# Second mixer: four bc projections taken from x before its norm is applied, dt fifth, and the normalisation moved to GpSimd

### What is the reference?

```python
def rms_norm_2(x, g):
    xf = x.astype(jnp.float32)
    y = xf * lax.rsqrt(jnp.mean(xf * xf, axis=-1, keepdims=True) + EPS)
    return (y * g.astype(jnp.float32)).astype(x.dtype)

# a second layer, in short
x = x + 0.5 * swiglu(rms_norm_2(x, ln_ffn1), ffn1_w13, ffn1_w2)
xm = rms_norm_2(x, ln_mix)
z, xbc, dt_raw, cq, ckv, kr, gates = split_cols(xm @ w_in, IN_SPLIT_SIZES)
# xbc: 2048 columns xs, then 4 x 128 columns b and 4 x 128 columns c ("bc")
xbc = jax.nn.silu(causal_depthwise_conv(xbc, conv_w, conv_b))      # 4 taps
dt = jax.nn.softplus(dt_raw + dt_bias)                             # 32 heads
...                                    # chunked scan, latent attention, merge, output
x = x + merged @ w_o
x = x + 0.5 * swiglu(rms_norm_2(x, ln_ffn2), ffn2_w13, ffn2_w2)
```

### What was edited?

The steps of the mixer now begin with bc 0 to 3, then dt, then bc 4 to 7; the weights are loaded in the order that fits. Beside each output tile of the feed-forward block, ScalarE and VectorE cut halves of x times its norm weight, without the root, into a buffer of their own (`raw_halves`), and ScalarE writes the same product whole into `xm`; the squares go to another tile. The four first projections take these halves, and the reciprocal root (one number for each token) is multiplied onto their results by VectorE, on the way out of PSUM into the convolution's pad; the convolution's base is then made from the pad by ScalarE. GpSimd multiplies `xm` by the reciprocal root in place, tile by tile; dt and all later projections use that, and its halves are cut two tiles for each of the four first steps.

```diff
+RAW = 4
-MIX_STEPS = ([("dt", 0)] + [("bc", j) for j in range(2 * SSD_GROUPS)] + [("xs", j) for j in range(KX)]
+MIX_STEPS = ([("bc", j) for j in range(RAW)] + [("dt", 0)] + [("bc", j) for j in range(RAW, 2 * SSD_GROUPS)]
+             + [("xs", j) for j in range(KX)]
...
+_DT = 3 * KF * KD // TILES
+ORDER_2 = [*range(_DT), *range(_DT + 1, _DT + 1 + RAW), _DT]
...
@@ gpsimd
+        pool.wait_ge(sem["rstd_ready"], norm_of["mix"] + 1)
+        for k in range(KD):
+            pool.tensor_tensor(xm[:, k, :], xm[:, k, :], rstd[:, :], ALU.mult).then_inc(sem["xm_ready"], 1)
@@ tensor
-        norm_part("mix", 1, KD - 1)
+        def first_raw(k):
+            if k == KD - 1:
+                norm_part("mix", 1, KD - 1)
+            x_halves(1)(k)
...
                 project_tok(g, lambda k, t: xm[:, k, t * P:(t + 1) * P], KD, SSD_HEADS,
-                            lambda k: pe.wait_ge(sem["xm_ready"], k + 1))
+                            lambda k: pe.wait_ge(sem["xm_ready"], KD + k + 1))
...
-                project_halved(g, x_high, x_low, KD, x_halves(1) if (kind, j) == ("bc", 0) else None)
+                raw = kind == "bc" and j < RAW
+                project_halved(g, raw_high if raw else x_high, raw_low if raw else x_low, KD,
+                               {("bc", 0): first_raw, ("bc", RAW): x_halves(2)}.get((kind, j)))
@@ scalar
+        def raw_x(k):
+            evacuated(act, g_free, H_FFN1_OUT + k)
+            act.activation(T["mix_sq"][:, k, :], x[:, k, :], ACT.Square).then_inc(sem["sq_ready"], 1)
+            weighed_high(raw_high(k), k, "ln_mix")
+            act.activation(xm[:, k, :], x[:, k, :], ACT.Copy, scale=p2("ln_mix")[:, k:k + 1]
+                           ).then_inc(sem["xm_ready"], 1)
...
-        evacuated(act, g_free, H_FFN1_OUT + KD - 1)
-        square(KD - 1)
         act_halves.ahead(act, gn(("bc", 0)), 1)
+        raw_x(KD - 1)
         root(norm_of["mix"])
-        x_halves()
         for i, (kind, j) in enumerate(MIX_STEPS):
             g = gn((kind, j))
             act_halves.ahead(act, g)
+            if kind == "bc" and j < RAW:
+                for k in (2 * j, 2 * j + 1):
+                    x_half(k)
...
+                if n < RAW:
+                    evacuated(act, g_free, g)
+                    act.activation(T["conv"][:, n % 2, :], T["cpad"][:, n % 2, CONV - 1:], ACT.Identity,
+                                   bias=p2("conv_b")[:, n:n + 1], scale=p2("conv_w")[:, last:last + 1]
+                                   ).then_inc(sem["pads_then_base_ready"], 1)
@@ vector
+        def raw_x_low(j):
+            if j >= 1:
+                weighed_low((1 - opening) * KD + j - 1, raw_low(j - 1), raw_high(j - 1), j - 1, "ln_mix")
+        def normed_low(k):
+            dve.wait_ge(sem["x_high_ready"], (2 - opening) * KD + k + 1)
+            dve.tensor_tensor(x_low(k), xm[:, k, :], x_high(k).bitcast(F32), ALU.subtract
+                              ).then_inc(sem["x_low_ready"], 1)
...
+            if j < RAW:
+                g = gn(kind)
+                dve.wait_ge(g_full, g + 1)
+                dve.tensor_tensor(pad[:, CONV - 1:], G[:, g % GB, 0:S], rstd[:, :], ALU.mult
+                                  ).then_inc(g_free[g % GB], 1)
+                dve.wait_ge(sem["pads_then_base_ready"], 2 + j)
...
-        ffn(H_FFN1, H_FFN1_OUT, 0, None if opening else norm_of["ffn1"], lambda j: None)
-        norm_x(norm_of["mix"], "ln_mix", 1, gn(("bc", 0)))
+        ffn(H_FFN1, H_FFN1_OUT, 0, None if opening else norm_of["ffn1"], raw_x_low, gn(("bc", 0)))
+        raw_x_low(KD)
+        inverse_std(norm_of["mix"])
         for i, (kind, j) in enumerate(MIX_STEPS):
             g = gn((kind, j))
             dve_halves.ahead(dve, g)
+            if kind == "bc" and j < RAW:
+                normed_low(2 * j)
+                normed_low(2 * j + 1)
```

More of the change, by code:

```diff
@@ L1127, in scalar @@
                 if what == U0:
-                    act.wait_ge(sem["pads_ready"], 2)
+                    act.wait_ge(sem["pads_then_base_ready"], 2)
                 copy_out(g, upad[:, what - U0, PADW:PADW + S])
@@ L1394, in vector @@
             scale_of(0, 1, "norm_mix")
-        dve.memset(upad[:, :, 0:PADW], 0.0).then_inc(sem["pads_ready"], 1)
-        dve.memset(upad[:, :, PADW + S:], 0.0).then_inc(sem["pads_ready"], 1)
+        dve.memset(upad[:, :, 0:PADW], 0.0).then_inc(sem["pads_then_base_ready"], 1)
+        dve.memset(upad[:, :, PADW + S:], 0.0).then_inc(sem["pads_then_base_ready"], 1)
         halves_of.ahead(dve, g_in(K0), 1)
@@ L1764, in x_low, with raw_high, raw_low @@
         return T["x_low"][:, k, :]
+    def raw_high(k):
+        return T["raw_halves"][:, 0, k, :]
+    def raw_low(k):
+        return T["raw_halves"][:, 1, k, :]
     def f_high(k):
@@ L1814, in sync @@
             sp.dma_start(T["par"][1][:, 0:NPAR_2], T["par2"][1]).then_inc(nxt.sem["par_loaded"], 16)
-        load_weights(sp, T["stream2"], layer, CHUNKS_2, ring, w_loaded, sem["w_used"], place)
+        load_weights(sp, T["stream2"], layer, CHUNKS_2, ring, w_loaded, sem["w_used"], place, ORDER_2)
         if nxt:
@@ L1914, in norm_part @@
             pe.wait_ge(sem["sq_ready"], i * KD + k + 1)
-            mm = pe.matmul(NORM[:, 0:S], T["ones_d"][:, :], xm[:, k, :], start=(k == 0), stop=(k == KD - 1))
+            mm = pe.matmul(NORM[:, 0:S], T["ones_d"][:, :], T["mix_sq"][:, k, :], start=(k == 0), stop=(k == KD - 1))
             if k == KD - 1:
@@ L2147, in tensor @@
                     side[what](n)
-        ffn(H_FFN2, H_FFN2_OUT, 2, f_pair, ffn2_norm, lambda j: None)
+        ffn(H_FFN2, H_FFN2_OUT, 3, f_pair, ffn2_norm, lambda j: None)
     def scalar(act):
@@ L2164, in square, with x_half @@
             act.activation(xm[:, k, :], x[:, k, :], ACT.Square).then_inc(sem["sq_ready"], 1)
[L2166 to L2171, removed]
+        def x_half(k):
+            act.wait_ge(sem["xm_ready"], KD + k + 1)
+            act.activation(x_high(k), xm[:, k, :], ACT.Copy).then_inc(sem["x_high_ready"], 1)
         def weighed_high(out, k, weight):
@@ L2306, in mix_square @@
             else:
-                evacuated(act, g_free, H_FFN1_OUT + j - 1)
-                square(j - 1)
+                raw_x(j - 1)
         def next_x(k):
@@ L2360, in scalar @@
                 if n == 0:
-                    act.wait_ge(sem["pads_ready"], 1)
-                act.wait_ge(g_full, g + 1)
+                    act.wait_ge(sem["pads_then_base_ready"], 1)
                 last = n * CONV + CONV - 1
-                act.activation(T["conv"][:, n % 2, :], G[:, g % GB, 0:S], ACT.Identity,
-                               bias=p2("conv_b")[:, n:n + 1], scale=p2("conv_w")[:, last:last + 1])
-                copy_out(g, T["cpad"][:, n % 2, CONV - 1:])
+                if n < RAW:
[3 more added lines that the diff above has]
+                                   ).then_inc(sem["pads_then_base_ready"], 1)
+                else:
+                    act.wait_ge(g_full, g + 1)
+                    act.activation(T["conv"][:, n % 2, :], G[:, g % GB, 0:S], ACT.Identity,
+                                   bias=p2("conv_b")[:, n:n + 1], scale=p2("conv_w")[:, last:last + 1])
+                    copy_out(g, T["cpad"][:, n % 2, CONV - 1:])
             elif kind == "z":
@@ L2430, in weighed_low, with ffn @@
                                      ).then_inc(sem["x_low_ready"], 1)
[L2432 to L2447, removed]
+        def raw_x_low(j):
[5 more added lines that the diff above has]
+                              ).then_inc(sem["x_low_ready"], 1)
+        def ffn(g0, g_out, i, norm, beside_out, ahead_of=None):
             def low(j):
@@ L2486, in ffn @@
                 beside_out(j)
+                if ahead_of is not None and j == KD - 1:
+                    dve_halves.ahead(dve, ahead_of, 1)
                 dve.wait_ge(g_full, g + 1)
@@ L2532, in conv @@
             kind = ("bc", j) if j < 2 * SSD_GROUPS else ("xs", j - 2 * SSD_GROUPS)
+            pad, out = T["cpad"][:, j % 2, :], T["conv"][:, j % 2, :]
+            if j < RAW:
[4 more added lines that the diff above has]
+                dve.wait_ge(sem["pads_then_base_ready"], 2 + j)
             evacuated(dve, g_free, gn(kind))
@@ L2535, in conv @@
                 dve.wait_ge(sem["conv_done"], j - 1)
-            pad, out = T["cpad"][:, j % 2, :], T["conv"][:, j % 2, :]
             wj = p2("conv_w")[:, j * CONV:(j + 1) * CONV]
@@ L2692, in vector @@
                 "rotate": rotate, "unit": unit, "softmax": softmax}
-        dve.memset(T["cpad"][:, :, 0:CONV - 1], 0.0).then_inc(sem["pads_ready"], 1)
+        dve.memset(T["cpad"][:, :, 0:CONV - 1], 0.0).then_inc(sem["pads_then_base_ready"], 1)
         dve.wait_ge(sem["par_loaded"], 16)
@@ L2758, in vector @@
                 if j >= 1:
-                    weighed_low((2 - opening) * KD + j - 1, f_low(j - 1), f_high(j - 1), j - 1, "ln_ffn2")
```

(13 more changed lines are left out.)

### What does the profiler show before the change?

How to read it: one execution, slowest core, us unless ns; L and a number is a source line. 1 busy time by engine, 2 the same in 40 slices (tenths; PEclk the granted TensorE clock), 3 DMA queues, 4 the chain that set the end, 5 groups by cost and what they waited for, 6 DMA issues and landing times.

```text
span 3422.0 us, 48351 instructions
## 1 busy us (share of the span) xinstructions
PE 3171.6 (93%) x16906; PEld 2414.4 (71%) x16906; DVE 2466.2 (72%) x4760; ACT 1669.1 (49%) x3743; POOL 1188.4 (35%) x1311
## 2 busy tenths in 40 slices
PE   6999999987899899989878999999999999999999
PEld 6986444443389754444424889999888888999988
DVE  8886766666687667766666868767787868767676
ACT  4743333333365433333334546756554646756553
POOL 3326677777623367777773000101000000102000
PEclk8999999999999999999999999999999999999999
DMA  8789999999976899999997554444565554444465
GB/s 333 242 338 386 409 409 408 407 407 409 390 253 200 333 409 409 409 409 406 408 409 288 188 181 142 127 148 133 163 189 180 185 184 141 135 143 134 157 190 160
DMA packets 258286, 936.98 MB, mean 274 GB/s; under 512 B 29312, under 2 KB 30720, under 8 KB 257792
## 3 DMA queue, kind: packets, MB, share of 16 engines
q0 software_dynamic: 161280, 587.27, 43.6%
q1 hardware_dynamic: 96768, 346.62, 31.0%
HBM read 932.73 MB, written 1.05 MB: 273 GB/s over the span
## 4 chain that ended last, share of the span: by engine, by line
PE 58%; DMA 14%; DVE 13%; POOL 9%; issue 5%; ACT 2%; DVEq 0%; ACTq 0%; POOLq 0%
PE G L439 12%; POOL rows L610 8%; DMA rows<-in_expert_v_dram,expert 7%; PE G L375 7%; DMA rows<-in_expert_u_dram,expert 7%; PE G L377 7%; PE G L378 7%; PE G L441 6%; PE M L949 5%; DVE rows L1517 4%; PE G L738 4%; PE G L1871 1%; PE G L445 1%; DVE w_low L356 1%; DVE query L458 1%
## 5 line engine op out<-in xcount | busy, mean ns | idle before, releaser
L949 PE MATMUL M<-rows,diag 128*128 128x512 f32 x2048 | 965.2, 609 | 159.7 <-DMA rows<-in_expert_v_dram,expert 149.5
L1517 DVE CUSTOM_DVE_ANT_0 rows<-rows,G 128x1024 f32<-128x1024 f32 x512 | 615.7, 1219 | 407.4 <-DMA rows<-in_expert_u_dram,expert 321.0
L356 DVE TENSOR_TENSOR w_low<-ring,w_high 128x1024 fp32r<-128x1024 f32 x560 | 690.1, 1235 | 245.7 <-ACT w_high L348 226.6
L949 PEld LDWEIGHTS M<-rows,diag 128*128 128x128 f32 x2048 | 367.8, 191 | 704.4 <-DMA rows<-in_expert_v_dram,expert 384.2
L348 ACT ACTIVATE w_high<-ring 128x1024 fp32r<-128x1024 f32 x560 | 590.7, 1057 | 249.9 <-PE G L439 124.8
L610 POOL DMA_INDIRECT rows<-in_expert_u_dram,expert x512 | 483.7, 945 | 193.6 <-issue 128.5
L610 POOL DMA_INDIRECT rows<-in_expert_v_dram,expert x512 | 482.6, 943 | 189.6 <-issue 122.7
L375 PE MATMUL G<-x_halves,w_high 128*128 128x256 f32 x1360 | 401.5, 295 | 5.4 <-DVE w_low L356 5.2
L378 PE MATMUL G<-x_halves,w_low 128*128 128x256 f32 x1360 | 386.7, 284 | 0.0
L1212 ACT ACTIVATE diag<-const,weight 128x128 f32<-128x128 f32 x512 | 197.6, 394 | 261.8 <-PE M L949 260.7
L377 PE MATMUL G<-x_halves,w_high 128*128 128x256 f32 x1104 | 315.1, 285 | 0.0
(11 more groups left out here) (447 smaller groups left out, 6171.5 us busy)
## 6 DMA issues: line engine op xcount, KB each, us to landing
ring<-in_stream_dram SPq DMA_DIRECT2D x612, 512.0 KB, 3.5
ada_ring<-in_ada_stream_dram POOLq DMA_DIRECT2D x80, 512.0 KB, 5.6
rows<-in_ada_stream_dram POOLq DMA_DIRECT2D x16, 512.0 KB, 12.2
rows<-in_stream_dram SPq DMA_DIRECT2D x16, 512.0 KB, 6.6
rows<-in_expert_u_dram,expert POOLq DMA_INDIRECT x512, 10.5
rows<-in_expert_v_dram,expert POOLq DMA_INDIRECT x512, 10.6
ada_ring<-in_stream_dram SPq DMA_DIRECT2D x8, 512.0 KB, 6.8
spare<-in_stream_dram SPq DMA_DIRECT2D x6, 512.0 KB, 7.3
```

The costliest lines, as they stand in the source:

```text
L356: dve.tensor_tensor(T["w_low"][:, part, :], T["ring"][:, place.slot(chunk, slots), :], T["w_high"][:, part, :].bitcast(F32), ALU.subtract) ...
L949: mm = pe.matmul(M[:, 2 * t + half, :], T["diag"][:, n % 4, :], T["v_rows"][:, n % SLOTS, half * 512:(half + 1) * 512], start=(h == 0 and ...
L1517: dve.tensor_tensor_reduce(row, row, TOKENS, 1.0, 0.0, ALU.mult, ALU.add, T["hid"][:, r, k:k + 1]).then_inc(sem["u_used"], 1)
```

### How long did it take before?

| | |
|---|---|
| time, median of 3 runs | 3424.58 us (3422.73 to 3425.78) |
| the profiled execution | 3423.87 us, span 3422.0 us |
| TensorE matmul busy | 3171.6 us, 93% |
| VectorE busy | 2466.2 us, 72% |
| ScalarE busy | 1669.1 us, 49% |
| GpSimd busy | 1188.4 us, 35% |
| mean granted TensorE clock | 0.984 |

### Faster or slower?

Run time stayed within half a per cent, up by 0.19%.

| | before | after |
|---|---|---|
| time, median of 20 runs | 3424.27 us (3420.91 to 3426.92) | 3431.76 us (3427.97 to 3435.91) |
| ratio | | 1.0019, 95% interval 1.0013 to 1.0025 |
| span of the profiled execution | 3422.0 us | 3431.7 us |
| TensorE matmul busy | 3171.6 us | 3170.8 us |
| VectorE busy | 2466.2 us | 2471.3 us |

The kernel became 7.5 us slower, a ratio of 1.0019, at the edge of what the forecast called no change. No engine has notably more work; the time is in waits and in TensorE's clock.

What follows compares the result with a forecast made beforehand. The prediction took VectorE to set the pace through the convolutions, then TensorE; 7.0 us off and 8.6 us on, less about 1.2 us, gave +0.4 us per layer, about +1 us in all: 3425 us, range 3412 to 3435.

Steps and rivals of the forecast that it cites:

- what the forecast called no change: Whole kernel: a time within 0.2% of the kernel before, given a chance of 0.47.
- TensorE gets up to 15 us per layer and just waits elsewhere: Second layers: bc 0 can start at about 2051, not 2066.6; up to 15 us per layer go on TensorE alone.
- VectorE sets the pace, and its softplus wait stays: Convolutions: VectorE is released little earlier; its 5.17 us wait for dt's softplus stays, only later.
- VectorE's chain grows by 0.4 us per layer: Last x to bc 7's convolution: 7.0 us off, 8.6 us on, less about 1.2 us for bc 1's weight half.
- the one for GpSimd's first tiles: VectorE's chain: a new wait of some 2 us for GpSimd's first two tiles, at up to 1.7 us each.
- The eight multiplications saved: VectorE's chain: it loses eight multiplications of about 0.48 us each, which GpSimd makes instead.
- moving a weight half ahead of the last x: VectorE's chain: bc 1's weight half moves ahead of the last x tile, taking off about 1.2 us.
- this wait: VectorE's chain: its wait for dt's matmuls, about 3.1 us, goes away.
- The other side, 3414 us by a lead of 5 us per layer: If VectorE's waits overlap better and bc 2 and 3's weight halves come early, TensorE keeps 5 us per layer: 3414 us.
- wide bounds: Whole kernel: the predicted time's range, 3412 to 3435 us around 3425 us.

### Why the forecast of almost no change held, and where its sum was off

The main cause: the change lets TensorE begin the mixer's projections nearly 15 us earlier (1.5 us ahead of the last x tile's end, not 13.2 us behind it), but the low halves of their weights come from VectorE, whose chain of work isn't shortened. That chain now holds, in the middle of the convolutions, the softplus of dt: three table loads of 1.28 us on ScalarE, a fourth for the SiLU behind them, and a weight half, 7.7 us in which VectorE waits 5.17 and 1.98 us. With copies in place of the softplus's table functions, so that none of these loads is left, the kernel with the change fell from 3431.76 to 3418.91 us (ratio to the kernel before 0.9984 and not 1.0019) and its stage (last x to first transposition of xs) from 55.0 to 49.3 us; the kernel without the change gained only 0.4 us in that stage. So the table functions cost 0.4 us where they used to stand and 5.7 us where the change puts them. The 55.0 us stand against 52.2 us before: 2.8 us in each of two layers. By the traces about 2.0 us of them are the growth of VectorE's chain beyond the slack it had, and at most 0.8 us are TensorE's low clock.

- **TensorE gets up to 15 us per layer and just waits elsewhere: right.** It waits 10.8 us in six places from bc 2 to bc 6 (0.5, 4.3, 0.4, 1.2, 2.7, 1.6 us). At bc 6 nothing is left of the lead; it starts 0.5 us later than before, counted from the last x.
- **VectorE sets the pace, and its softplus wait stays: right.** The wait is 5.17 us in both kernels, and the wait behind it for the weight half 1.98 us, 0.25 before.
- **VectorE's chain grows by 0.4 us per layer: too small, and the sum's main miss.** At the weight half of xs 0, 37.4 us behind the last x before, it has grown by 3.4 us. Its waits came out as summed: from 10.0 to 13.7 us, where the forecast's terms make 3.8 more. In them the one for GpSimd's first tiles was smaller than said, 1.3 and not 2 us, and one for ScalarE at bc 2 (0.5 us) had no term. Its work was to fall by 3.4 us and fell by 0.4. Three terms make up these 3.0 us. The eight multiplications saved were put at 3.8 us, but the stretch of them and the low halves of the normalised x fell only from 5.9 to 3.4 us, 2.5 us. There was no term for VectorE's taps and weight half being slower beside GpSimd: 1.2 us (2.23 for 1.53, 1.74 for 1.22). And none for the last raw low half, 0.5 us ahead of the reciprocal. It and longer waits for ScalarE and the mean square used up what moving a weight half ahead of the last x was to win: the reciprocal came 0.2 us earlier (2.4 instead of 2.6 us behind the last x) and not 1.2. With GpSimd's multiplication cut to 8 of 256 columns the stage fell by 2.7 us, level with before.
- **TensorE's clock: missing from the sum.** TensorE worked 1.65 of 6.0 us ahead of bc 6; then the granted clock was 0.50 (1.2 GHz) and bc 6 took 5.2 us and not 2.9. With the cumulative sums of dt moved away from VectorE's chain ahead of xs 0, the stage was 56.8 us; with TensorE kept busy through the gap by 13 matmuls of constants besides, the clock stayed at 1.00 and the stage was 54.3 us. So the low clock can cost 2.5 us. In the kernel with the change as it is, VectorE has the low weight half of xs 0 ready only 0.8 us before TensorE takes it, so that the clock's part of the 2.8 us is at most 0.8; no run measured it alone. Before, the low clock fell on dt and the start of bc 0: dt, paced first by the normalised x and all at 0.50, took 8.4 us (3.7 us at 1.00 in the kernel with the change), and VectorE waited 3.14 us for its end. The forecast rightly took this wait off.
- **The other side, 3414 us by a lead of 5 us per layer: not reached.** It was a lag of 2.8 us. Without the softplus's table loads the stage is 2.9 us shorter than in the kernel before, and 2.4 us shorter than in that kernel with the same edit.

The sum foretold 1 us more and 7.5 us came (ratio 1.0019, 1.0013 to 1.0025). That the number held is in part the luck of wide bounds, as the measured time lies 3.2 us below the upper one; its reason, that VectorE and not TensorE decides, is the one the runs confirm.

What the single edits win doesn't add up to the lag: taking the table loads out also closes the gap in which the clock falls, and less work beside GpSimd shortens the same chain. How much of the 5.7 us is the clock's wasn't separated.

The Trainium skill, ScalarE: Activation LUTs, section "What ACT_TABLE_LOAD costs", gives about 1283 ns for a table load, and the traces' 1.28 us agree; it adds a drain of about 1380 ns for each switch. Here the load starts 0.02 us behind the activation ahead of it (2082.81 + 0.26, then 2083.09), the next activation 0.01 us behind the load (2083.09 + 1.28, then 2084.38), and the measurement decides: the load alone is counted.

### What carries over to other kernels?

Starting the bottleneck engine earlier pays only as far as its feeders start earlier too: count what the feeding engine does between the two ends of the stage before counting the bottleneck's gap. A long serial stretch of another engine (here softplus with its table loads) is cheap at a place where everybody waits anyway and dear in the middle of a pipeline with two steps of slack; moving work past it moves that too. And a gap that is only moved takes the low clock to its new place. Before counting that as a loss, look when the feeder has the next piece ready: here a projection lost 2.3 us, of which at most 0.8 us reached the end of the stage.

### What did the hardware show that I had not expected?

- TensorE came back from 6.0 us in which it was busy 1.65 us at a granted clock of 0.50, and stayed there for the 24 matmuls of a projection, 5.2 us. In a gap of 5.8 us filled with constant products the clock was 1.00, and 1.00 behind it.
- Two neighbouring steps on VectorE (three taps, a weight half) took 46% and 43% longer beside GpSimd's multiplications (2.23 for 1.53 us, 1.74 for 1.22 us); with GpSimd on 8 columns the taps took 1.53 us.
